# Two head pairs of an HGRN2 branch: from one loop per pair to one run of sixteen jobs

## The chip, the cores and the metric

The kernel runs on the eight cores of one Trainium2 chip. Each core runs the same program on its own tokens: cores 0 to 3 take one latent sequence of 2048 tokens each, cores 4 to 7 eight context sequences of 256 tokens each. The cores exchange nothing. The metric is the device time in microseconds of the slowest core.

## The reference

Two trunk layers, each with a token mixer of four branches and a feed-forward network. The stage that the change touches is branch B, a linear recurrence in both directions over the tokens, for four heads of 64 channels:

```
q, f_fw, f_bw, i, g = slices of (h @ w_in)          # 256 channels each
lf = logaddexp(log lb, log1p(-lb) + log_sigmoid(f)) # log of the forget gate
# per chunk of 32 tokens, bcum = cumsum of lf in the chunk:
scores  = (q * exp(bcum)) . (k * exp(-bcum)), lower triangle
o_intra = scores @ v
S_next  = exp(blast) * S + (k * exp(blast - bcum))^T v
o_inter = (q * exp(bcum)) @ S
o = o_fw + flip(o_bw)
o = o * rsqrt(mean(o*o, per head) + eps) * norm_g * silu(g)
```

It also returns the final state of each direction and head.

## The kernel before

Tokens stand along the free axis in four groups of 512 (`GT`), channels on the partitions. The four heads are two *head pairs* `p` of 128 channels. The stage sits between the first norm (`rms_to_h`) and the convolution branch, once per layer (lines 630 to 891). Its weights lie in three bf16 buffers loaded ahead: `BA0` (q and both forget gates of pair 0), `BA1` (the same of pair 1) and `BI` (input i and gate g of both pairs).

For each pair, one after the other (line 662):

- **The value projection** (lines 671 to 683): four groups of 32 matmuls of 128 columns write i, tokens on the partitions, into PSUM. ScalarE copies each group to `v_tm`. The groups alternate between two banks (`zbank`).
- **Eight jobs** (line 684): groups 0 to 3 forward (`dr` 0), then 3 to 0 backward (`dr` 1). A job has three parts. `prep` projects the forget gate and q (two runs of eight matmuls of 512 columns, both into bank `PB`), and makes gates, cumulative sums and exponentials in a chain that goes back and forth between ScalarE and VectorE. It changes ScalarE's function table twice (sigmoid, then logarithm and exponential). It ends in `qp`, `kp` and `kh`. `kv` turns `kh` tile by tile on TensorE, masks it on VectorE (`khT`, line 760), multiplies it with `v_tm` (line 765), and runs the state chunk by chunk: VectorE writes `Sbuf` (line 791), ScalarE its bf16 copy `Sbf` (line 795). At the end of every eight chunks the state goes out by two DMAs from `Sbuf`. `sc` makes the masked scores (lines 819, 822) and the output (lines 827, 833) in two PSUM banks, and adds it to `o_acc` (lines 840, 843).
- **Steps** (lines 846 to 850): first `prep(0)` alone, then in step k `prep(k+1)`, `kv(k)` and `sc(k-1)` together. Step 0 has no `sc`, step 7 no `prep`, step 8 only `sc(7)`. A *full step*, 1 to 6, has all three.
- **Post-processing** (lines 853 to 891): two generators make the mean square with one matmul per group (line 868), its inverse root on ScalarE (lines 870, 872) and the product with `o_acc` (line 874). Then two generators project g (eight matmuls a group), take Silu of it (line 884), and write `ob_out` (line 886). Here two banks and four tiles are in use.

Every engine runs its instructions in the order in which they were written. Within one step that order comes from a planner, `run_sched`: it takes the first of its generators whose next instruction could start, by its own estimate, without leaving its engine idle, else the one that could start soonest. `prep` stands first, then `kv`, then `sc`. The steps themselves are written one after another, so that no instruction of a step stands ahead of one of the step before on its engine. There is no wait for all engines between steps.

`S.op` and `S.dma` put in the waits that reads and writes of named tiles ask for. State transfers are issued by SyncE, weights by GpSimd. The load of the convolution's weights into the buffer of `BA0` (line 852) is written after the steps of pair 0. Its instruction waits only for the last reader of that buffer, the q projection of `prep(7)` of pair 0.

Of the kernel before, what the change touches and what calls it, by code (L numbers as in the profile page):

```python
# [7 lines left out]
BF16 = mybir.dt.bfloat16  # L8
AF = mybir.ActivationFunctionType
# [3 lines left out]
NT = 2048  # L13
# [326 lines left out]
def build_program(n_layers=L, taps=(), stop_after=None):  # L340
# [36 lines left out]
    def U(prefix):  # L377
        uid[0] += 1
        return f"{prefix}{uid[0]}"

    with ExitStack() as es0:
# [231 lines left out]
        for l in range(n_layers if stop_after != "prep" else 0):  # L613
          try:
            with ExitStack() as esl:
# [14 lines left out]
                with ExitStack() as es:  # L630
                    S.fence()
                    v_tm = T(es, U("v_tm"), [128, 16, 128], BF16)
                    o_acc = T(es, U("o_acc"), [128, NT])
# [4 lines left out]
                    kp32 = T(es, U("kp32"), [128, GT])  # L638
# [5 lines left out]
                    Sbuf = T(es, U("Sbuf"), [128, 16, 128])  # L644
# [17 lines left out]
                    for p in range(2):  # L662
                        cols1 = [OFF["q"] + p * 128, OFF["f_fw"] + p * 128, OFF["f_bw"] + p * 128]
                        cols2 = [OFF["i"] + p * 128, OFF["g"] + p * 128]
                        wA, kA = pre["BA0"] if p == 0 else pre["BA1"]
# [3 lines left out]
                        wi = lambda kc, p=p: ((2 * p) * 8 + kc) * 128  # L669
                        wg = lambda kc, p=p: ((2 * p + 1) * 8 + kc) * 128  # L670
                        for tq in range(4):
                            bank = zbank()
                            for ti in range(4):
                                tt = tq * 4 + ti
                                for kc in range(KC):
                                    op("pe", lambda e: e.matmul(ps[bank][:, ti * 128:(ti + 1) * 128],
                                                                lhsT=h[:, kc, tt * 128:(tt + 1) * 128],
                                                                rhs=wBb[:, wi(kc):wi(kc) + 128],
                                                                start=(kc == 0), stop=(kc == KC - 1)),
                                       reads=[kB, ("h", tq)], writes=[("ps", bank)])  # L680
                            op("act", lambda e: e.activation(out=v_tm[:, tq * 4:(tq + 1) * 4, :].rearrange("p a b -> p (a b)"),
                                                             in_=ps[bank][:], func=AF.Copy),
                               reads=[("ps", bank)], writes=[("v_tm", tq)])
                        jobs = [(0, g_) for g_ in (0, 1, 2, 3)] + [(1, g_) for g_ in (3, 2, 1, 0)]
# [13 lines left out]
                        def prep(k):  # L698
                            dr, g = jobs[k]
# [20 lines left out]
                            else:  # L720
# [10 lines left out]
                                     reads=[bbk], writes=["kp32"], aset="lnexp")  # L731
# [3 lines left out]
                                     reads=["kp32", "k_t"], writes=["kp32"])  # L735
                            tk[kp.name] = yield OP("act", lambda e: e.activation(out=kp[:], in_=kp32[:], func=AF.Copy),
                                                   reads=["kp32"], writes=[kp.name])
# [3 lines left out]
                                                   reads=["kp32", e1_t.name], writes=[kh.name])  # L741

                        def kv(k):
                            dr, g = jobs[k]
# [4 lines left out]
                            if dr not in chain:  # L749
                                chain[dr] = dict(Sprev=s0t[:, dr * 2 + p, :], Sprev_key=[("s0t", dr, p, 0), ("s0t", dr, p, 1)],  # L750
                                                 Sprev_b=s0b[:, dr * 2 + p, :], Sprev_bkey="s0b", Sprev_btok=s0b_tok, first=True)
                            cs = chain[dr]
                            tiles = [0, 1, 2, 3] if dr == 0 else [3, 2, 1, 0]
                            s_start[k] = {}
                            for ti in tiles:
# [8 lines left out]
                                for j in range(4):  # L764
                                    yield OP("pe", lambda e: e.matmul(ps[kvb][:, j * 128:(j + 1) * 128], lhsT=kt[:, j, :],  # L765
                                                                      rhs=v_tm[:, tt, :], start=True, stop=True),
                                             reads=[kt.name, ("v_tm", tt // 4)], writes=[("ps", kvb)], n=128)
                                chunks = [0, 1, 2, 3] if dr == 0 else [3, 2, 1, 0]
                                for j in chunks:
                                    c = tt * 4 + j  # L770
                                    seg_start = (c % 8 == 0) if dr == 0 else (c % 8 == 7)
                                    if seg_start and not cs["first"]:
# [16 lines left out]
                                    slot = ti * 4 + j  # L789
# [5 lines left out]
                                    tok_ = yield OP("act", lambda e: e.activation(out=Sbf[:, slot, :], in_=Sbuf[:, slot, :], func=AF.Copy),  # L795
                                                    reads=[("Sbuf", slot)], writes=[(Sbf.name, slot)], n=128)
                                    cs["Sprev_b"], cs["Sprev_bkey"], cs["Sprev_btok"] = Sbf[:, slot, :], (Sbf.name, slot), tok_
                            if k == NJ - 1 or jobs[k + 1][0] != dr:
# [5 lines left out]
                        def sc(k):  # L804
                            dr, g = jobs[k]
# [6 lines left out]
                            for ti in tiles:  # L812
# [11 lines left out]
                                for hh in range(2):  # L824
# [4 lines left out]
                                             reads=[(ptt.name, hh), ("v_tm", tt // 4)], writes=[("ps", ob)], n=128)  # L829
# [6 lines left out]
                            for hh in range(2):  # L836
                                hp = slice(64 * hh, 64 * hh + 64)
                                ob = obk[hh]
                                if dr == 0:
                                    yield OP("act", lambda e: e.activation(out=o_acc[hp, gs], in_=ps[ob][hp, :], func=AF.Copy),  # L840
                                             reads=[("ps", ob)], writes=[("o_acc", g, hh)])
                                else:
                                    yield OP("dve", lambda e: e.tensor_tensor(out=o_acc[hp, gs], in0=o_acc[hp, gs], in1=ps[ob][hp, :], op=ALU.add),
                                             reads=[("ps", ob), ("o_acc", g, hh)], writes=[("o_acc", g, hh)])
# [12 lines left out]
                        silk = ["kp32", e1s[0].name]  # L857
# [478 lines left out]
```

How the kernel before makes its waits and increments, by code:

```python
    def _wait(self, e, tok):  # L47
        key, val, sem = tok
        if key == e and e == "pe":
            return
        if self.seen[e].get(key, 0) >= val:
            return
        self.engs[e].wait_ge(sem, val)
        self.nwaits += 1
        self.seen[e][key] = val
# [52 lines left out]
    def op(self, e, fn, reads=(), writes=(), expect=(), dur=None, aset=None):  # L108
        reads, writes = self._flat(reads), self._flat(writes)
        for (k_, t_) in expect:
            assert self.lastw.get(k_) == t_, f"emission-order violation on {k_}"
        t0 = self.est_start(e, reads, writes, aset)
        if e == "act" and aset is not None:
            self.actset = aset
        if e == "pool":
            for t in getattr(self, "fence_toks", []):
                self._wait(e, t)
        self._deps(e, reads, writes)
        inst = fn(self.engs[e])
        self.cnt[e] += 1
        self.ninst += 1
        inst.then_inc(self.sem[e], 1)
        tok = (e, self.cnt[e], self.sem[e])
        self.efree[e] = t0 + (dur if dur is not None else {"pe": 0.25, "act": 0.6, "dve": 0.65, "pool": 1.2}.get(e, 0.5))
        self.tfin[(e, self.cnt[e])] = self.efree[e]
        self._commit(tok, reads, writes)
        return tok
# [1 line left out]
    def dma(self, e, out, in_, reads=(), writes=(), scoped=False, dma_us=None):  # L129
# [12 lines left out]
        for tk in self._dep_toks(reads, writes):  # L142
            t0 = max(t0, self.tfin.get((tk[0], tk[1]), 0.0))
        self.engs[e].dma_start(out=out, in_=in_).then_inc(self.dsems[i], 16)
        self.ninst += 1
```

## Time and profile before

| | |
|---|---|
| median of 3 runs | 3490.73 us (3490.39 to 3763.83) |
| profiled execution | 3488.44 us, its slowest core's span 3487.4 us |
| spans of the eight cores | 3459.7 to 3487.4 us |
| TensorE busy | 2562.9 us (73% of the span) |
| VectorE busy | 1694.8 us (49%) |
| ScalarE busy | 943.4 us (27%) |
| the HGRN2 stage, layer 0 | from 127.5 to about 547 us |
| the HGRN2 stage, layer 1 | from about 1827 to about 2239 us |

The profile is that of core 1, the slowest. Times within it count from the start of its span. A window gives the busy time of each engine in a stretch, and the share of TensorE's full clock that was granted there: 1.00 is 2.4 GHz and 0.50 is 1.2 GHz throughout, and what lies between is a mix of the two. In the chain of waits each piece is released by the piece before it, so its sum is the time that passed.

### The profile page before, as it was taken

To read this page: it belongs to the slowest core of one execution; us is meant where nothing else is said; L and a number is where in the kernel's file an instruction comes from. 1 tells how busy PE (TensorE), PEld (TensorE's weight loads), DVE (VectorE), ACT (ScalarE), POOL (GpSimd) and SP (SyncE) were. 2 spreads that over 40 slices of the span, in tenths; PEclk is the share of its full clock that TensorE was granted. 3 is DMA by queue.
4 is the path that set the end of the run, shared out by engine and by line. 5 is a ranking of instruction groups with operands and counts; after the bars stand their busy time and mean duration, and the time that the engine had idled before them with its cause. 6 is when DMAs were issued, how large, how long until landed. Compare 5 with 4: busy or idle time off the path is not lost.

```text
span 3487.4 us, 41438 instructions; the slowest of 8 cores (3459.7 to 3487.4 us)
## 1 busy us (share of the span) xinstructions
PE 2562.9 (73%) x13048; PEld 1168.1 (33%) x13048; DVE 1694.8 (49%) x2573; ACT 943.4 (27%) x1799; POOL 425.8 (12%) x433
## 2 busy tenths in 40 slices
PE   1466657853499959999956556695339996899995
PEld 0233323421144424444423333332114442344442
DVE  0465675756455551222245746595755555122124
ACT  1453542310122231101035455322012223110103
POOL 2300000001121041001050000000011104100103
PEclk9865668976699979999966676697669997999997
DMA  9000002808443105333420000100044320443433
GB/s 184 8 4 15 3 4 37 109 1 121 41 44 31 27 1 49 44 33 37 49 22 4 17 3 4 20 7 0 0 42 43 32 28 1 44 48 32 39 40 97
DMA packets 274821, 118.75 MB, mean 34 GB/s; under 512 B 206640, under 2 KB 266288, under 8 KB 274608
## 3 DMA queue, kind: packets, MB, share of 16 engines
q0 software_dynamic: 253584, 95.80, 25.2%
q1 hardware_dynamic: 21024, 20.30, 2.1%
q8 instruction: 111, 1.82, 0.2%
q14 instruction: 102, 0.84, 0.1%
HBM read 201.36 MB, written 10.49 MB: 61 GB/s over the span
## 4 chain that ended last, share of the span: by engine, by line
PE 68%; DVE 14%; issue 6%; DMA 5%; ACT 4%; POOL 3%; DVEq 0%; SPq 0%; ACTq 0%; POOLq 0%
PE ps L472 35%; PE ps L1274 9%; PE ps L694 6%; PE ps L1227 3%; DMA wp<-ada_w 3%; PE ps L1190 2%; DVE Sbuf L791 2%; DVE khT L760 2%; PE ps L972 2%; PE ps L970 2%; PE ps L974 2%; PE ps L765 1%; PE ps L833 1%; ACT h L596 1%; POOL sq L566 1%
## 5 line engine op out<-in xcount | busy, mean ns | idle before, releaser
L472 PE MATMUL ps<-h,wp 128*128 128x512 bf16 x5632 | 1292.3, 386 | 198.2 <-DVE uc_out L1082 59.1
L472 PEld LDWEIGHTS ps<-h,wp 128*128 128x128 bf16 x5632 | 551.1, 99 | 892.5 <-issue 269.3
L1259 DVE TENSOR_TENSOR act<-ps,sil 128x512 bf16<-128x512 f32 x176 | 121.8, 692 | 515.9 <-PE ps L472 475.0
L1274 PE MATMUL ps<-act,wp 128*128 128x512 bf16 x1408 | 304.5, 379 | 0.0
L1256 ACT ACTIVATE sil<-ps 128x512 f32<-128x512 f32 x176 | 105.1, 597 | 646.8 <-PE ps L472 646.8
L1202 ACT ACTIVATE sg<-ps 128x512 f32<-128x512 f32 x256 | 152.9, 597 | 397.0 <-PE ps L472 377.2
L694 PE MATMUL ps<-h,wp 128*128 128x512 bf16 x640 | 220.5, 509 | 27.7 <-DVE qp L732 16.1
L765 PE MATMUL ps<-v_tm,khT 128*128 128x128 bf16 x512 | 67.2, 275 | 201.5 <-DVE khT L760 201.4
L795 ACT ACTIVATE Sbf<-Sbuf 128x128 bf16<-128x128 f32 x512 | 156.6, 309 | 209.2 <-DVE Sbuf L791 178.8
L1277 DVE SCALAR_TENSOR_TENSOR x<-ps,mod,x 128x512 f32<-128x512 f32 x128 | 96.1, 751 | 207.7 <-PE ps L1274 207.7
L1274 PEld LDWEIGHTS ps<-act,wp 128*128 128x128 bf16 x1408 | 137.8, 98 | 166.1
L791 DVE SCALAR_TENSOR_TENSOR Sbuf<-Sbuf,e_t,ps 128x128 f32<-128x128 f32 x448 | 153.9, 343 | 74.5 <-PE ps L765 36.5
L144 POOL DMA_DIRECT2D wp<-w_in x92 | 81.2, 906 | 861.8 <-PE ps L694 258.2
L144 POOL DMA_DIRECT2D wp<-ffn_w x104 | 94.2, 912 | 727.1 <-PE ps L472 533.9
L568 PE MATMUL ps<-sq,cbf_sb 128*128 128x512 bf16 x160 | 80.7, 589 | 128.9 <-POOL sq L566 68.3
L581 DVE TENSOR_TENSOR ntmp<-x,rstd 128x512 f32<-128x512 f32 x160 | 129.0, 868 | 77.4 <-ACT rstd L573 74.1
L1205 DVE TENSOR_TENSOR pr<-ps,sg 128x512 f32<-128x512 f32 x128 | 88.6, 692 | 137.7 <-PE ps L472 135.5
L957 DVE SCALAR_TENSOR_TENSOR acc<-upad,cpk_sb,acc 128x2048 f32<-128x2048 f32 x60 | 141.1, 2351 | 5.7 <-DVE acc L957 0.5
L563 ACT ACTIVATE sq<-x 128x512 bf16<-128x512 f32 x60 | 35.6, 617 | 347.6 <-DVE x L1277 155.9
L566 POOL TENSOR_TENSOR sq<-x 128x512 bf16<-128x512 f32 x80 | 94.7, 1201 | 258.9 <-DVE x L1230 178.7
L827 PE MATMUL ps<-PT,v_tm 128*64 128x128 bf16 x256 | 70.2, 274 | 72.9 <-DVE PT L822 71.7
L694 PEld LDWEIGHTS ps<-h,wp 128*128 128x128 bf16 x640 | 74.7, 123 | 138.2 <-issue 109.1
(184 smaller groups left out, 2929.3 us busy)
## 6 DMA issues: line engine op xcount, KB each, us to landing
wp<-ada_w POOLq DMA_DIRECT2D x24, 1024.0 KB, 11.6
wp<-ffn_w POOLq DMA_DIRECT2D x88, 256.0 KB, 5.6
wp<-w_in POOLq DMA_DIRECT2D x84, 256.0 KB, 7.7
wp<-ffn_w POOLq DMA_DIRECT2D x16, 704.0 KB, 8.0
x<-xT SPq DMA_DIRECT2D x32, 256.0 KB, 22.1
yT<-ntmp SPq DMA_DIRECT2D x32, 256.0 KB, 3.3
wp<-w_in POOLq DMA_DIRECT2D x4, 1024.0 KB, 9.3
wp<-w_o POOLq DMA_DIRECT2D x4, 1024.0 KB, 9.4
```

The lines of the kernel that those rows point to most:

```text
L144: self.engs[e].dma_start(out=out, in_=in_).then_inc(self.dsems[i], 16)
L472: op("pe", lambda e: e.matmul(ps[bank][0:M, :], lhsT=lhsT, rhs=h[:, kc, g * GT:(g + 1) * GT], start=(kc == 0), stop=(kc == KC - 1)), reads ...
L566: yield OP(SQ_ENG[kc], lambda e: e.tensor_tensor(out=sqt[:], in0=xin, in1=xin, op=ALU.mult), reads=[("x", kc, g)], writes=[sqt.name])
L581: yield OP("dve", lambda e: e.tensor_tensor(out=tt[:], in0=x[:, kc, gs], in1=rt[:], op=ALU.mult), reads=[("x", kc, g), rt.name], writes=[t ...
L694: yield OP("pe", lambda e: e.matmul(ps[bank][:], lhsT=lhsT, rhs=h[:, kc, g * GT:(g + 1) * GT], start=(kc == 0), stop=(kc == KC - 1)), read ...
L791: yield OP("dve", lambda e: e.scalar_tensor_tensor(out=Sbuf[:, slot, :], in0=sp_ap, scalar=e1_t[:, dcol:dcol + 1], in1=ps[kvb][:, j * 128: ...
L795: tok_ = yield OP("act", lambda e: e.activation(out=Sbf[:, slot, :], in_=Sbuf[:, slot, :], func=AF.Copy), reads=[("Sbuf", slot)], writes=[ ...
L957: op("dve", lambda e: e.scalar_tensor_tensor(out=accv, in0=upad[:, :, k:k + 64], scalar=cp(f"caw{l}", k, 1), in1=accv, op0=ALU.mult, op1=A ...
L1202: op("act", lambda e: e.activation(out=sgt_[:], in_=ps[gb][:], func=AF.Sigmoid), reads=[("ps", gb)], writes=[sgt_.name])
L1256: op("act", lambda e: e.activation(out=st_[:], in_=ps[b1][:], func=AF.Silu), reads=[("ps", b1)], writes=[st_.name])
L1259: op("dve", lambda e: e.tensor_tensor(out=act[:, jj, gs], in0=ps[b2][:], in1=st_[:], op=ALU.mult), reads=[("ps", b2), st_.name], writes=[( ...
L1274: op("pe", lambda e: e.matmul(ps[bank][:], lhsT=wt[:, jj * 256 + nn * 128:jj * 256 + nn * 128 + 128], rhs=act[:, jj, gs], start=(jj == 0), ...
```

## The change

The loop over the head pairs becomes one run over sixteen jobs `(p, dr, g)`, eight of pair 0 and then eight of pair 1, with the same steps. So steps 7 and 8 of pair 0 and the first `prep` and step 0 of pair 1 are now steps like the others. `prep`, `kv` and `sc` take `p` from the job.

- The value projection becomes a generator `vt(p, tq)`, all in bank `PB`. The four groups of pair 0 run ahead of `prep(0)`. Those of pair 1 stand one each ahead of `prep` in steps 2 to 5, in the same generator.
- The post-processing of pair 0 becomes a generator `post_g(0, g)`, one group each ahead of `prep` in steps 9 to 12, in the same generator. It uses bank `PB` and the tiles `f_t`, `k_t` and `sqb`. Post-processing of pair 1 stays as it was.
- `v_tm` and `o_acc` are there twice. The state buffer `Sbuf` has 8 slots in place of 16, so that a slot is written again after 8 chunks.
- The load of the convolution's weights is written after all the steps.

```diff
-                    v_tm = T(es, U("v_tm"), [128, 16, 128], BF16)
-                    o_acc = T(es, U("o_acc"), [128, NT])
+                    v_tms = [T(es, U("v_tm"), [128, 16, 128], BF16) for _ in range(2)]
+                    o_accs = [T(es, U("o_acc"), [128, NT]) for _ in range(2)]
...
-                    Sbuf = T(es, U("Sbuf"), [128, 16, 128])
+                    NSL = 8
+                    Sbuf = T(es, U("Sbuf"), [128, NSL, 128])
...
-                    for p in range(2):
...
-                        for tq in range(4):
-                            bank = zbank()
+                        def vt(p, tq):
+                            wi = wis[p]
                             for ti in range(4):
                                 tt = tq * 4 + ti
                                 for kc in range(KC):
...
+                                    yield OP("pe", lambda e: e.matmul(ps[PB][:, ti * 128:(ti + 1) * 128], ...), n=128)
+                            yield OP("act", lambda e: e.activation(out=v_tms[p][...], in_=ps[PB][:], func=AF.Copy),
+                                     reads=[("ps", PB)], writes=[("v_tm", p, tq)])
+
-                        jobs = [(0, g_) for g_ in (0, 1, 2, 3)] + [(1, g_) for g_ in (3, 2, 1, 0)]
+                        jobs = [(p_, dr_, g_) for p_ in range(2) for (dr_, g_) in ((0, 0), (0, 1), (0, 2), (0, 3), (1, 3), (1, 2), (1, 1), (1, 0))]
...
-                                    slot = ti * 4 + j
+                                    slot = (ti * 4 + j) % NSL
+                                    slotf = ti * 4 + j
...
+                        def post_g(p, g):
+                            gs = slice(g * GT, (g + 1) * GT)
+                            o_acc = o_accs[p]
+                            okeys = [("o_acc", p, g, 0), ("o_acc", p, g, 1)]
+                            yield OP("act", lambda e: e.activation(out=sqb[:], in_=o_acc[:, gs], func=AF.Square), reads=okeys, writes=["sqb"])
+                            yield OP("pe", lambda e: e.matmul(ps[PB][:], lhsT=blk_bf, rhs=sqb[:], start=True, stop=True),
+                                     reads=["sqb", "cbf"], writes=[("ps", PB)], n=512)
+                            yield OP("act", lambda e: e.activation(out=f_t[:], in_=ps[PB][:], func=AF.Ln, bias=epsD, scale=1.0 / 64),
+                                     reads=[("ps", PB), "mpk"], writes=["f_t"], aset="lnexp")
+                            yield OP("act", lambda e: e.activation(out=f_t[:], in_=f_t[:], func=AF.Exp, scale=-0.5),
+                                     reads=["f_t"], writes=["f_t"], aset="lnexp")
+                            yield OP("dve", lambda e: e.tensor_tensor(out=f_t[:], in0=f_t[:], in1=o_acc[:, gs], op=ALU.mult),
+                                     reads=["f_t"] + okeys, writes=["f_t"])
+                            yield from zmm_g(PB, wBb, kB, wgs[p], g)
+                            yield OP("act", lambda e: e.activation(out=k_t[:], in_=ps[PB][:], func=AF.Silu),
+                                     reads=[("ps", PB)], writes=["k_t"], aset="silu")
+                            yield OP("dve", lambda e: e.scalar_tensor_tensor(out=ob_out[:, p, gs], in0=f_t[:], scalar=cp(f"hng{l}", p, 1), in1=k_t[:],
+                                                                             op0=ALU.mult, op1=ALU.mult),
+                                     reads=["f_t", "k_t", "cpk"], writes=[("ob_out", p, g)])
+
+                        def seq(*gens):
+                            for g_ in gens:
+                                if g_ is not None:
+                                    yield from g_
+
+                        run_sched(S, seq(vt(0, 0), vt(0, 1), vt(0, 2), vt(0, 3)))
                         run_sched(S, prep(0))
                         for step in range(NJ + 1):
-                            run_sched(S, prep(step + 1) if step + 1 < NJ else None,
+                            extra = []
+                            if 2 <= step <= 5:
+                                extra.append(vt(1, step - 2))
+                            if 9 <= step <= 12:
+                                extra.append(post_g(0, step - 9))
+                            run_sched(S, seq(*extra, prep(step + 1) if step + 1 < NJ else None),
                                       kv(step) if step < NJ else None,
                                       sc(step - 1) if step >= 1 else None)
-                        if p == 0:
-                            pre["A"] = wload(w_kc(w_in[l], 0, 512), 128, (8, 512), pin=True, buf=0)
+                        p = 1
+                        o_acc = o_accs[1]
+                        wg = wgs[1]
+                        pre["A"] = wload(w_kc(w_in[l], 0, 512), 128, (8, 512), pin=True, buf=0)
```

## Rows read from the trace of the kernel before

**Rows 1.** The view of the cores: span and mean granted TensorE clock.

```profile
core 1: 3487.4 us, clock 0.835
```

**Rows 2.** The page: granted clock in tenths, 40 slices of 87.2 us.

```profile
PEclk9865668976699979999966676697669997999997
```

**Rows 3.** Windows: us, busy (count) PE, PEld, DVE, ACT, POOL, clock, DMA share, GB/s.

```profile
169.00:297.00 128.00, 82.56 (x504) 42.84 (x504) 87.26 (x224) 67.87 (x155) 0.95 (x1) 0.59 0.07 12
378.00:501.00 123.00, 76.70 (x504) 40.55 (x504) 87.65 (x225) 67.89 (x155) 0.00 (x0) 0.65 0.02 4
1865.00:1988.20 123.20, 76.96 (x504) 40.74 (x504) 86.99 (x225) 67.96 (x155) 0.95 (x1) 0.67 0.07 13
2066.00:2190.00 124.00, 77.51 (x504) 41.08 (x504) 86.89 (x225) 68.14 (x155) 0.00 (x0) 0.65 0.02 4
297.00:378.00 81.00, 46.55 (x332) 25.74 (x332) 38.16 (x89) 35.85 (x75) 0.00 (x0) 0.63 0.01 3
1988.20:2066.00 77.80, 43.01 (x332) 24.90 (x332) 37.73 (x87) 35.36 (x72) 0.00 (x0) 0.70 0.01 3
```

**Rows 4.** Chain of waits inside one step: start us, us, what.

```profile
227.65 3.41 PE ps L694 x8
231.28 0.70 DVE khT L760
```

**Rows 5.** Windows over single steps, columns as in rows 3.

```profile
272.50:297.00 24.50, 15.65 (x84) 7.80 (x84) 16.28 (x41) 11.07 (x26) 0.95 (x1) 0.50 0.30 46
297.00:319.80 22.80, 9.56 (x74) 6.07 (x74) 15.27 (x44) 7.94 (x27) 0.00 (x0) 0.50 0.02 4
...
480.00:501.00 21.00, 12.05 (x84) 6.51 (x84) 15.90 (x40) 10.66 (x25) 0.00 (x0) 0.74 0.02 5
501.00:522.00 21.00, 9.56 (x74) 6.08 (x74) 13.94 (x40) 7.45 (x24) 0.00 (x0) 0.50 0.02 4
...
1948.80:1967.30 18.50, 11.98 (x84) 6.54 (x84) 13.72 (x35) 9.47 (x21) 0.00 (x0) 0.78 0.02 5
```

**Rows 6.** Timeline between the head pairs of layer 0: start us, us, instruction.

```profile
337.66 1.28 ACT L884 ACT_TABLE_LOAD   x1 [1.99 <-PE ps L694]
...
338.95 0.60 ACT L884 ACTIVATE kp<-ps 128x512 f32<-128x512 f32 x1
...
343.14 7.31 PE L676 MATMUL ps<-wp,h 128*128 128x128 bf16 x128
...
345.19 0.60 ACT L681 ACTIVATE v_tm<-ps 128x512 bf16<-128x512 f32 x1 [1.08 <-PE ps L676]
...
350.29 1.89 PE L694 MATMUL ps<-h,wp 128*128 128x512 bf16 x8
...
360.94 0.69 DVE L738 TENSOR_TENSOR kh<-kp,e_t 128x512 bf16<-128x512 f32 x1
```

**Rows 7.** Timeline at the start of the first head pair of layer 0.

```profile
136.27 5.36 PE L676 MATMUL ps<-wp,h 128*128 128x128 bf16 x64 [3.77 <-ACT v_tm L681]
```

**Rows 8.** Timeline of one preparation inside a full step, first and last instruction.

```profile
378.99 3.62 PE L694 MATMUL ps<-h,wp 128*128 128x512 bf16 x8
...
394.15 0.68 DVE L738 TENSOR_TENSOR kh<-kp,e_t 128x512 bf16<-128x512 f32 x1
```

**Rows 9.** Timeline of the first post-processing of head pair 0, layer 0.

```profile
328.61 0.62 ACT L866 ACTIVATE sqb<-o_acc 128x512 bf16<-128x512 f32 x1
...
329.51 0.58 PE L868 MATMUL ps<-sqb,cbf_sb 128*128 128x512 bf16 x1 [1.59 <-ACT sqb L866]
...
330.19 0.69 ACT L870 ACTIVATE f_t<-ps,mpk_sb 128x512 f32<-128x512 f32 x1 [0.45 <-PE ps L868]
```

**Rows 10.** Transfers issued in the stage of layer 0: KB each, us to landing.

```profile
st<-Sbuf SPq DMA_DIRECT2D x64, 16.0 KB, 1.8
wp<-w_in POOLq DMA_DIRECT2D x1, 1024.0 KB, 8.6
```

**Rows 11.** The state transfers by tile: issue time on SyncE in ns, min/median/max.

```profile
L144 SPq DMA_DIRECT2D st<-Sbuf x128: 466/497/1063, 165.1 to 2213.5; - x128
```

More of the change, by code:

```diff
@@ L661, in build_program @@
                     KVB = (1, 4)
-                    for p in range(2):
-                        cols1 = [OFF["q"] + p * 128, OFF["f_fw"] + p * 128, OFF["f_bw"] + p * 128]
-                        cols2 = [OFF["i"] + p * 128, OFF["g"] + p * 128]
-                        wA, kA = pre["BA0"] if p == 0 else pre["BA1"]
+                    for _flat in range(1):
+                        wAs = [pre["BA0"], pre["BA1"]]
                         wBb, kB = pre["BI"]
@@ L675, in build_program @@
                                 for kc in range(KC):
[L676 to L683, printed above, removed]
-                        jobs = [(0, g_) for g_ in (0, 1, 2, 3)] + [(1, g_) for g_ in (3, 2, 1, 0)]
+                                    yield OP("pe", lambda e: e.matmul(ps[PB][:, ti * 128:(ti + 1) * 128],
+                                                                      lhsT=h[:, kc, tt * 128:(tt + 1) * 128],
+                                                                      rhs=wBb[:, wi(kc):wi(kc) + 128],
+                                                                      start=(kc == 0), stop=(kc == KC - 1)),
+                                             reads=[kB, ("h", tq)], writes=[("ps", PB)], n=128)
+                            yield OP("act", lambda e: e.activation(out=v_tms[p][:, tq * 4:(tq + 1) * 4, :].rearrange("p a b -> p (a b)"),
+                                                                   in_=ps[PB][:], func=AF.Copy),
+                                     reads=[("ps", PB)], writes=[("v_tm", p, tq)])
+                        jobs = [(p_, dr_, g_) for p_ in range(2) for (dr_, g_) in ((0, 0), (0, 1), (0, 2), (0, 3), (1, 3), (1, 2), (1, 1), (1, 0))]
                         NJ = len(jobs)
@@ L766, in kv @@
                                                                       rhs=v_tm[:, tt, :], start=True, stop=True),
-                                             reads=[kt.name, ("v_tm", tt // 4)], writes=[("ps", kvb)], n=128)
+                                             reads=[kt.name, ("v_tm", p, tt // 4)], writes=[("ps", kvb)], n=128)
                                 chunks = [0, 1, 2, 3] if dr == 0 else [3, 2, 1, 0]
@@ L804, in sc @@
                         def sc(k):
-                            dr, g = jobs[k]
+                            p, dr, g = jobs[k]
+                            v_tm, o_acc = v_tms[p], o_accs[p]
                             qp, kp = qps[k % 3], kps[k % 3]
@@ L828, in sc @@
                                                                       start=True, stop=False),
-                                             reads=[(ptt.name, hh), ("v_tm", tt // 4)], writes=[("ps", ob)], n=128)
+                                             reads=[(ptt.name, hh), ("v_tm", p, tt // 4)], writes=[("ps", ob)], n=128)
                                     for j in range(4):
@@ L874, in post_stat @@
                                 ptok2[g] = yield OP("dve", lambda e: e.tensor_tensor(out=rg[:], in0=rg[:], in1=o_acc[:, gs], op=ALU.mult),
[L875 removed]
+                                                    reads=[rgk, ("o_acc", p, g, 0), ("o_acc", p, g, 1)], writes=[rgk])
                         def post_gate(th):
```

43 lines of the change are left out of this document (22 added, 21 removed).

## The prediction

> **What bounds the kernel now.** I first read the view of the cores: the slowest spans 3487.4 us at a mean granted clock of 0.835 [rows 1]. The page then shows where the clock is lost: slices 3 to 6 and around 22 to 25, the two HGRN2 stages, stand at tenths of 5 to 7, most others at 9 [rows 2]. So I cut these stages into windows. Twenty-four full steps (a preparation, a state run and a score part together) take 128.0, 123.0, 123.2 and 124.0 us by sixes, 498.2 us or 20.8 us each [rows 3]. VectorE, the busiest engine beside TensorE, works 87 of 125 us in them: no engine is full, and what the reader should see is a chain that changes engines. The chain of waits inside one step shows it: a projection of eight matmuls blocks TensorE for 3.41 us, and VectorE's masked copy `khT` of 0.70 us, whose input stands behind that block, starts only then [rows 4].
>
> How full is a step, then? Compare a step with a preparation to the next one without: 24.5 against 22.8 us, and 21.0 against 21.0 us, although the preparation brings 6.1 us of TensorE in the first pair [rows 5]. A preparation costs a step 0 to 1.7 us. The state run and the scores set the step's length, and preparation fits in their gaps. That is the row that speaks for putting more work there.
>
> The transitions between the pairs are the loss: from the end of `prep(7)` of pair 0 to the end of `prep(1)` of pair 1 pass 81.0 us in layer 0 and 77.8 us in layer 1 [rows 3], with step 7, step 8, post-processing, value projection, `prep(0)` and step 0 in a row.
>
> **What is removed.** The two transitions become two full steps each. Together that is 81.0 + 77.8 - 4 x 20.8 = 75.6 us, with the standalone post-processing and value projection of pair 1 or 0 inside that sum; what they cost in their new places follows. Replacing by the mean step is a choice; the bounds are four steps at 18.5 and at 24.5 us, 74 and 98 us, so 61 to 85 us.
>
> **First value projection, now in one bank.** With two banks, 128 matmuls run without a break in 7.31 us, 1.83 us a group [rows 6]; at the start of layer 0 a group took 2.68 [rows 7]. In one bank each group also waits for ScalarE's copy of 0.60 us [rows 6] and two hand-offs of about 0.1: 3.2 us over four groups. At the start ScalarE waits for the initial state, and TensorE then has one group done in place of two: up to another 2.7. Between 3.2 and 5.9 us I take 4.7, as the second part is partly overlapped: 9.4 us in two layers.
>
> **Value projection of pair 1, in steps 2 to 5.** The floor is the preparation's own price, 0 us a step [rows 5]. The ceiling is that it lies wholly ahead of the chain: 32 matmuls of 128 columns at the lower clock, a quarter of 3.62 / 8 = 0.45 us each [rows 8], or 3.6 us, and a copy with hand-offs, 0.8: 4.4 us. I take 2, near the floor's row, which is the same engines in the same generator, but not at it, because it makes the preparation's chain longer: eight times, 16 us.
>
> **Post-processing of pair 0, in steps 9 to 12.** It is one chain until bank `PB` is free: square 0.62, matmul 0.58, logarithm 0.69 [rows 9], g projection 1.89 [rows 6] to 3.62 [rows 8], table load 1.28, Silu 0.60 [rows 6], and some 0.6 of hand-offs: 6.3 to 8.0 us. The last product runs beside the forget gate's projection. A preparation takes 11.3 us alone (350.29 to 361.63) [rows 6] and 15.8 us in a step (378.99 to 394.83) [rows 8]. A full step of 20.8 us leaves 5.0 us in which no preparation runs; I count half of it as unavoidable, since TensorE still finishes the step before. A step with post-processing then needs 2.5 + 8.0 + 11.3 to 15.8: 21.8 to 26.3 us against 20.8. The ceiling is 10 us a step, the 8.0 stretched by contention like a preparation (some 1.3 times); the floor is 0. I take 4.5: state run and scores end early in such a step, so much of the preparation runs alone. Eight times, 36 us.
>
> The table loads in that chain: a load of 1.28 us starts at 337.66, and its function starts at 338.95, so nothing stands between [rows 6]. The Trainium skill, page "ScalarE: Activation LUTs", section "What ACT_TABLE_LOAD costs", gives about 2.66 us for a switch, with a drain of 1.38. By the page the change would cost eight more drains, an estimated 11 us more; by this row none, and the row decides.
>
> **Edits that I cost at nothing.** The convolution's weights still wait only for the last reader of their buffer, so their load (8.6 us to land [rows 10]) starts where it did; if it started only after the last step, 17 us of post-processing of pair 1 would cover it. Halving `Sbuf`: eight chunks are half a step, about 10 us, and within it two issues of 0.5 us on SyncE [rows 11] and a landing of 1.8 us [rows 10] must pass; if they did not, VectorE would wait, and the state run behind it. The second `v_tm` and `o_acc` add no instruction.
>
> **Sum.** -75.6 + 9.4 + 16 + 36 = -14.2 us. The profiled execution took 3488.4, so 3474; it lies 2.3 us under the median of the runs, so I forecast **3476 us**.
>
> **Rivals.** (a) *The extra work is free, and lifts the clock.* In steps at a granted 0.74 to 0.78 a step takes 18.5 to 21.0 us, at 0.50 up to 24.5 [rows 5]. The dense stretch of value projection ended in a projection of 1.89 us, the upper level of 2.4 GHz, where the loaded one took 3.62, the lower of 1.2 [rows 6, 8]. If the added matmuls keep the upper level longer, they pay for themselves: value projection 0, post-processing 1.0 a step (21.8 less 20.8) or 8 us, with the first projection 9.4: -58 us, 3432; with 2 us gained in eight steps, 3416. Against it: the post-processing's handovers to ScalarE leave TensorE idle between its blocks. The Trainium skill, page "TensorE: Matmul & The Clock Gate", Part 1, says that activity releases the throttle; it stands on the side of this rival.
>
> (b) *One bank becomes the bound, and the kernel is slower.* All additions share `PB` and one generator with preparation. If that chain, not state run and scores, sets steps 2 to 5 and 9 to 12, both ceilings hold: 8 x 4.4 + 8 x 10 + 9.4 = 125 us against 75.6, +49: 3540. It decides from the point at which the sixteen loaded steps cost more than (75.6 - 9.4) / 16 = 4.1 us each on average. For it: the 21.8 to 26.3 us above. Against: preparation in a step now has room.
>
> (c) *The state run waits for its DMAs* through the shorter `Sbuf`. Each microsecond of wait at 56 segment ends is 56 us: 3532 for one. Against: 10 us of room for 2.8.
>
> (d) *The work does not interleave*, as the planner writes post-processing after the other parts. That gives the times of (b).
>
> **How the numbers follow.** Forecast 0.57, at 3445 to 3505 (value projection 0.5 to 3.5 us a step, post-processing 2 to 6.5), (a) 0.21, (b) with (d) 0.18, (c) 0.04. The range 3428 to 3522 takes in the forecast's own range, over half of (a) and the near part of (b). Two per cent, 70 us, is about what a measurement of this kernel can tell from no change. Faster than 3421 needs (a) with its clock gain and the high bound of the saving: 0.06. Slower than 3560 needs (b) beyond its ceilings, or (c): 0.03. Within: 0.91.
>
> **What would show it.** Windows of the sixteen-job run: steps 7 and 8 should take 18 to 25 us each, steps 2 to 5 about 23, steps 9 to 12 about 25, and the transition work should be gone between them. Step 9 to 12 at 21 us shows (a), at 30 (b). The granted clock of the stage stays at 0.6 to 0.7 by my forecast; 0.8 shows (a). VectorE waiting for a DMA before line 791 shows (c). I am wrong in mechanism if steps without additions change by more than 2 us, or if another stage moves.

## The result and the profile after

The changed kernel takes **3598.76 us** (median of 8 runs, 3597.41 to 3600.15), the kernel before 3488.01 in the same comparison. The ratio is 1.0321 [1.031, 1.0333], about 110 us slower. The forecast was 3476 us, with a range that ended at 3522. The comparisons here and below leave out runs in which a die of the chip ran at a lower clock; for e5, e6, e10 and e11 that left one run of the kernel before, 3488.2 us, so their times stand without an interval.

The view of the cores of the changed kernel: the slowest one, which the rows below follow.

```profile
core 0: 3598.6 us, clock 0.824
```

It was 3487.4 at 0.835 [rows 1]. The page's clock line of the changed kernel, 40 slices of 90 us:

```profile
PEclk9965556977599988999977666698759998899997
```

The two HGRN2 stages (slices 3 to 7 and 22 to 26) still stand at 5 to 7, as in [rows 2]; the low slices behind them (9 to 11, 29 and 30) belong to other stages, and are low before the change too. So I cut the two stages again. Windows of the changed kernel, columns as in [rows 3]: steps 2 to 5 (value projection of pair 1 added), steps 6 to 8 (nothing added; the old transition falls here), steps 9 to 12 (post-processing of pair 0 added), all of layer 0; then steps 2 to 5 and 9 to 12 of layer 1. I cut a step from one preparation's last ScalarE copy `kp` to the next one's.

```profile
190.70:315.20 124.50, 66.51 (x477) 41.11 (x478) 66.44 (x162) 53.11 (x120) 0.00 (x0) 0.62 0.01 3
315.20:379.70 64.50, 43.45 (x241) 21.46 (x238) 41.26 (x103) 29.03 (x63) 0.95 (x1) 0.53 0.14 19
379.70:516.20 136.50, 78.05 (x385) 35.63 (x386) 69.23 (x168) 65.05 (x138) 0.00 (x0) 0.55 0.01 3
1951.90:2075.00 123.10, 66.22 (x477) 40.93 (x478) 66.36 (x163) 53.08 (x120) 0.00 (x0) 0.62 0.01 3
2131.10:2265.60 134.50, 74.26 (x385) 34.23 (x386) 69.24 (x169) 65.06 (x139) 0.00 (x0) 0.63 0.01 3
```

Three unloaded steps take 64.5 us, 21.5 each, about the mean of before, 20.8 [rows 3]: the transitions are gone, as intended. But a step with value projection takes 31 us, and one with post-processing 34. TensorE is busy 0.53 to 0.57 of them (66.51 of 124.50, 78.05 of 136.50), where the full steps of before had 0.62 to 0.65 (76.70 of 123.00, 82.56 of 128.00 [rows 3]). There is more work in these steps, and still more idle time.

Where that idle time lies shows the timeline of one such step, step 3 of the changed kernel, from one `kp` to the next. The columns are start, duration, instruction, and in brackets the idle time before it and what ended it.

```profile
224.10 0.63 ACT L738 ACTIVATE kp<-kp32t 128x512 bf16<-128x512 f32 x1 [1.25 <-DVE kp32t L736]
...
226.94 0.60 ACT L681 ACTIVATE v_tm<-ps 128x512 bf16<-128x512 f32 x1 [2.21 <-PE ps L676]
...
227.96 1.90 PE L695 MATMUL ps<-h,wp 128*128 128x512 bf16 x8
...
235.45 1.06 ACT L799 ACTIVATE Sbf<-Sbuf 128x128 bf16<-128x128 f32 x4
...
243.58 0.31 ACT L799 ACTIVATE Sbf<-Sbuf 128x128 bf16<-128x128 f32 x1 [0.35 <-DVE Sbuf L795]
243.91 1.28 ACT L708 ACT_TABLE_LOAD   x1
245.20 0.60 ACT L708 ACTIVATE f_t<-ps 128x512 f32<-128x512 f32 x1
...
245.94 3.57 PE L695 MATMUL ps<-h,wp 128*128 128x512 bf16 x8 [4.73 <-ACT f_t L708]
...
247.06 1.28 ACT L716 ACT_TABLE_LOAD   x1 [1.26 <-DVE k_t L714]
...
249.09 1.23 DVE L717 TENSOR_TENSOR_SCAN b_t<-mpk_sb,f_t 128x512 f32<-128x512 f32 x1 [2.10 <-ACT f_t L716]
...
254.12 0.69 DVE L740 TENSOR_TENSOR kh<-kp32t,e_t 128x512 bf16<-128x512 f32 x1
```

Read it from the ScalarE lines (ACT). The group of the value projection is copied to `v_tm` at 226.94, the forget gate's projection is done by 229.9 (227.96 + 1.90), and its sigmoid on ScalarE (line 708) could start then. It starts at 245.20, behind its table load, and behind the last of the sixteen state copies (`Sbf`, line 799) of the step. From there the whole remaining chain of the preparation runs, 10.2 us to the next `kp`. What else runs in that time is shown by the window over it (same kernel and columns as above); the second row is the same stretch of step 11.

```profile
243.90:254.10 10.20, 4.33 (x16) 1.69 (x17) 4.87 (x7) 4.94 (x6) 0.00 (x0) 0.50 0.01 3
472.10:482.30 10.20, 3.79 (x10) 1.15 (x10) 4.87 (x7) 5.00 (x7) 0.00 (x0) 0.50 0.01 3
```

In 10.2 us TensorE is busy 4.33, and 3.57 of that is the preparation's own q projection (245.94). State run and scores of the step are finished; the other matmuls in the window are the first of the next step. **The preparation is no longer hidden; it stands at the end of the step, alone.** Step 11 shows the same with post-processing (timeline of ScalarE in the changed kernel):

```profile
451.38 0.69 ACT L858 ACTIVATE f_t<-ps,mpk_sb 128x512 f32<-128x512 f32 x1 [1.23 <-PE ps L856]
...
457.80 1.28 ACT L865 ACT_TABLE_LOAD   x1 [2.61 <-PE ps L695]
...
471.85 0.31 ACT L799 ACTIVATE Sbf<-Sbuf 128x128 bf16<-128x128 f32 x1 [0.35 <-DVE Sbuf L795]
472.17 1.28 ACT L708 ACT_TABLE_LOAD   x1
...
475.33 1.28 ACT L716 ACT_TABLE_LOAD   x1 [1.26 <-DVE k_t L714]
...
482.38 0.63 ACT L738 ACTIVATE kp<-kp32t 128x512 bf16<-128x512 f32 x1 [0.97 <-DVE kp32t L736]
```

The post-processing itself (451.38, Silu's table at 457.80) is early. It is the preparation's sigmoid and logarithm (472.17, 475.33) that come behind the last state copy (471.85).

**Why they come last (theory T).** ScalarE runs in written order, and the planner writes it. In its estimate of a start (lines 104, 105) it adds 1.3 us to an instruction that changes ScalarE's table, and it takes an instruction at once only if that leaves its engine no idle time by its estimates. So a sigmoid is never "at once"; it is taken only when neither the state run nor the scores have anything that starts sooner. Once the preparation has missed its place at the beginning of the step, both have such a thing until near their end. Unloaded, its two projections stand first in the step and the sigmoid gets in ahead of all state copies, the logarithm behind four. With a group of other work ahead in its generator, it does not. The count, from the order of ScalarE's instructions (the same in both layers), of the state copies of a step that stand ahead of its sigmoid and of its logarithm, of 16 (e1 is the first experiment, below):

```
                                   sigmoid   logarithm
e1 (nothing added), each step         0          4
changed kernel, steps 2 and 5         4         16
changed kernel, steps 3 and 4        16         16
changed kernel, steps 9 to 12        16         16
```

### The profile page after: what moved, and what is told of

Read it like the earlier page. It is cut to its first block, busy times and chain, and to the rows that moved or that the text cites. A ratio compares the mean times of both kernels' runs of the same rounds, so it can differ in the third digit from the quotient of the medians.

```text
span 3598.6 us, 41536 instructions; the slowest of 8 cores (3578.9 to 3598.6 us)
## 1 busy us (share of the span) xinstructions
PE 2604.8 (72%) x13048; PEld 1189.6 (33%) x13048; DVE 1704.6 (47%) x2573; ACT 953.1 (26%) x1805; POOL 428.3 (12%) x433
## 3 DMA queue, kind: packets, MB, share of 16 engines
q0 software_dynamic: 253584, 95.80, 23.5%
## 4 chain that ended last, share of the span: by engine, by line
PE 66%; DVE 14%; issue 6%; ACT 5%; DMA 5%; POOL 3%; DVEq 0%; SPq 0%; ACTq 0%; POOLq 0%
PE ps L472 34%; PE ps L1312 8%; PE ps L695 5%; PE ps L1265 3%; DMA wp<-ada_w 3%; DVE Sbuf L795 2%; PE ps L1228 2%; PE ps L838 2%; PE ps L1010 2%; DVE khT L763 2%; PE ps L1008 2%; PE ps L1012 2%; PE ps L768 2%; PE ps L676 1%; PE ps L832 1%
## 5 line engine op out<-in xcount | busy, mean ns | idle before, releaser
L472 PE MATMUL ps<-h,wp 128*128 128x512 bf16 x5632 | 1298.3, 387 | 195.1 <-DVE uc_out L1120 59.1
L695 PE MATMUL ps<-h,wp 128*128 128x512 bf16 x640 | 236.5, 538 | 104.0 <-ACT f_t L708 57.4
L763 DVE TENSOR_TENSOR khT<-pst,mpk_sb 128x512 bf16<-128x512 bf16 x128 | 87.8, 686 | 58.4 <-PE pst L760 57.5
```

The source lines that it names most:

```text
L472: op("pe", lambda e: e.matmul(ps[bank][0:M, :], lhsT=lhsT, rhs=h[:, kc, g * GT:(g + 1) * GT], start=(kc == 0), stop=(kc == KC - 1)), reads ...
L695: yield OP("pe", lambda e: e.matmul(ps[bank][:], lhsT=lhsT, rhs=h[:, kc, g * GT:(g + 1) * GT], start=(kc == 0), stop=(kc == KC - 1)), read ...
L763: yield OP("dve", lambda e: e.tensor_tensor(out=kt[:], in0=apx(pst[:, ti * 128:ti * 128 + 1], [[0, 4], [1, 128]]), in1=apx(mp("cmask"), [[ ...
```

## Experiments

The rival to T throughout is R: the added work itself is too long for the one chain through bank `PB`, in any order. C, where an expectation names it, is a cost of the flat run itself or of the smaller state buffer (the prediction's (c)). The indented passages were written before the run that they stand with. The code is abridged.

**e1: the flat run alone.** Nothing is added to the steps; both value projections run ahead in two banks, both post-processings behind.

```diff
-run_sched(S, seq(vt(0, 0), vt(0, 1), vt(0, 2), vt(0, 3)))
+run_sched(S, seq(*[vt(p_, tq_, zbank()) for p_ in range(2) for tq_ in range(4)]))
-    if 2 <= step <= 5:  extra.append(vt(1, step - 2))
-    if 9 <= step <= 12: extra.append(post_g(0, step - 9))
...
+for p in range(2):   # around the post-processing behind the loop
```

> The sixteen-job run alone: both value projections dense and in two banks ahead of it, both post-processings in their old two-generator form behind it, Sbuf with 8 slots. T (the planner's surcharge of 1.3 us for a change of ScalarE's table pushes the preparation behind the state run in the loaded steps, and its tail runs uncovered): no step is loaded here, so only the fill and drain of one pair goes: about 15 us a layer, 3458 us (3445 to 3470). C (the flat run or the 8-slot Sbuf costs by itself): 3500 us or more, with steps above 22 us.

Measured: 3449.46 us, ratio 0.9884 [0.9867, 0.9901]; about 40 us faster than before. Windows of e1, columns as above: steps 2 to 5 and 9 to 12 of both layers, and last a stretch inside step 2 from the sigmoid to the next `kp`.

```profile
192.80:277.10 84.30, 53.84 (x341) 28.20 (x341) 58.33 (x151) 46.70 (x107) 0.00 (x0) 0.64 0.02 4
341.40:422.30 80.90, 48.42 (x341) 26.48 (x341) 58.66 (x154) 48.30 (x113) 0.00 (x0) 0.71 0.02 5
1868.90:1957.80 88.90, 59.70 (x341) 30.42 (x341) 58.28 (x151) 46.47 (x106) 0.00 (x0) 0.54 0.02 4
2021.10:2101.60 80.50, 48.29 (x341) 26.43 (x341) 58.60 (x154) 48.34 (x112) 0.00 (x0) 0.71 0.02 5
202.10:213.40 11.30, 8.76 (x63) 4.69 (x60) 7.67 (x22) 6.64 (x16) 0.00 (x0) 0.65 0.00 1
```

The first four are the steps without additions, 20.1 to 22.2 us each; the longest are those at the lowest granted clock, 0.54. The changed kernel's loaded steps are longer by 40.2, 34.2, 55.6 and 54.0 us. ScalarE in step 2 (timeline of e1):

```profile
200.87 1.28 ACT L708 ACT_TABLE_LOAD   x1 [1.06 <-PE pst L760]
202.16 0.60 ACT L708 ACTIVATE f_t<-ps 128x512 f32<-128x512 f32 x1
...
206.14 1.28 ACT L716 ACT_TABLE_LOAD   x1
...
209.76 0.76 ACT L799 ACTIVATE Sbf<-Sbuf 128x128 bf16<-128x128 f32 x2 [1.70 <-DVE Sbuf L795]
...
213.46 0.63 ACT L738 ACTIVATE kp<-kp32t 128x512 bf16<-128x512 f32 x1
```

The copies up to the sigmoid are the last of the step before; this step's own sixteen all stand behind it (four ahead of the logarithm, more from 209.76 on). From the table load to `kp` the chain takes 12.6 us, longer than the changed kernel's 10.2. But it is covered: in the stretch from the sigmoid on TensorE has 63 instructions, where the changed kernel's had 16.

**e2 and e3: one addition at a time.** e2 is the changed kernel without `post_g(0)` in the steps (it runs behind, in the old form), e3 without `vt(1)` (both value projections ahead, two banks).

```diff
-    if 9 <= step <= 12: extra.append(post_g(0, step - 9))   # e2
-    if 2 <= step <= 5:  extra.append(vt(1, step - 2))       # e3
```

> The changed kernel with only the post-processing of pair 0 taken out of the steps (it runs behind the loop in its old form). T: steps 2 to 5 still take 30 to 33 us, as the sigmoid and logarithm stand behind the state copies; 3458 + 8 x 10.3 - 14 + 16 for the first projection in one bank: about 3542 us. R (one bank: the added work lengthens the preparation's chain by its own length, whatever the order): 8 x 4.4 in place of 8 x 10.3, about 3495 us.

> The changed kernel with only the value projections taken out of the steps (both dense and in two banks ahead of the loop); the post-processing of pair 0 stays in steps 9 to 12. T: steps 9 to 12 still take 29 to 40 us, 13 us a step more than a flat one: 3458 + 8 x 13.3 - 32, about 3532 us. R: 8 us a step at most, about 3490 us.

Measured: e2 3535.79, ratio 1.0125 [1.0105, 1.0145]; e3 3528.13, 1.0108 [1.0091, 1.0126]. Each addition is paid by itself, +86 and +79 us over e1; together they would make 3614, and the changed kernel has 3599. The windows of steps 2 to 5 and 9 to 12 (one kernel each) show that a group's price hardly depends on the other (124.50 and 134.50 us, in the changed kernel 124.50 and 136.50):

```profile
195.50:320.00 124.50, 66.54 (x477) 41.17 (x478) 66.42 (x162) 53.12 (x120) 0.00 (x0) 0.62 0.01 3
381.70:470.70 89.00, 58.10 (x341) 29.81 (x341) 58.56 (x154) 48.51 (x112) 0.00 (x0) 0.56 0.02 4
```

```profile
193.00:277.30 84.30, 53.91 (x341) 28.21 (x341) 58.21 (x151) 46.61 (x107) 0.00 (x0) 0.64 0.02 4
341.60:476.10 134.50, 74.65 (x385) 34.57 (x386) 69.19 (x168) 65.27 (x139) 0.00 (x0) 0.60 0.01 3
```

These rows also bound a second rival, that the loaded steps are long because TensorE's clock is low in them. Steps 9 to 12 of e2 have no addition and the same instructions as those of e1 (341 matmuls), with as many state copies ahead of sigmoid and logarithm. They take 89.00 us at a granted clock of 0.56, against 80.90 at 0.71. So a clock lower by that much costs some 8 us in four steps, where the additions cost 34 to 56.

**e4: the same instructions in another order.** The planner's surcharge is zero within the stage; nothing else differs from the changed kernel.

```diff
-            t += 1.3
+            t += getattr(self, "swpen", 1.3)   # S.swpen = 0.0 ahead of the steps, 1.3 behind the stage
```

> The changed kernel with the same instructions in another order: in this stage the planner's surcharge for a change of ScalarE's table is 0 in place of 1.3 us, so that sigmoid and logarithm stand ahead of most state copies. T: the preparation's tail is covered again, steps 2 to 5 take 22 to 25 us and steps 9 to 12 24 to 28 us, together 3460 to 3510 us. R: the chain through one bank is as long as before, 3570 us or more.

Measured: 3517.51, ratio 1.0075 [1.0055, 1.0095]. That lies 8 us above T's range, and 52 below R's bound: 81 of the 149 us between e1 and the changed kernel come back by order alone (the stage has 37 table loads a layer in both).

**e5: the same in the kernel before.** Steps without additions should show whether the surcharge costs something there too.

> The kernel before with the planner's surcharge at 0 in this stage: the control of e4. There the steps without added work took some 0.9 us more than those of e1, with 24 such steps in the kernel before. T: the surcharge does no harm in unloaded steps, and taking it away costs about 20 us: 3500 to 3515 us. If taking it away were a gain in itself, 3460 us or less, e4 would not speak for T.

Measured: 3553 to 3564 us against 3488: slower by about 67, and I had expected 12 to 27. A miss: in unloaded steps the surcharge is useful. Steps 2 to 5 of pair 0 in layer 0 of e5:

```profile
190.20:283.90 93.70, 59.31 (x348) 31.42 (x349) 59.16 (x154) 46.91 (x107) 0.00 (x0) 0.55 0.02 4
```

That is 23.4 us a step; the same four take 85.7 in the kernel before. On ScalarE the logarithm stands ahead of all sixteen state copies there, where it stood behind four. So earlier is not always better, and T holds for loaded steps only; that this place of the logarithm is what costs was not tested by itself. e4's unloaded steps have the same order, so its remainder over e1 is in part what they lose.

**e11: surcharge zero in the eight loaded steps alone.**

```diff
+    S.swpen = 0.0 if extra else 1.3      # per step, with e4's line in the planner
```

> The changed kernel with the surcharge at 0 in the eight loaded steps alone, 1.3 in the others. It splits what is left of e4 over e1, 68 us. T with the added work's own price: unloaded steps as in e1, loaded ones as in e4 (23.2 and 28.2 us): 3449 + 8 x 2.1 - 14 + 16 + 8 x 8.2 - 32 = 3500 us. If it comes out near 3517, the price lies in the loaded steps alone; near 3470, e4's rest was the order of the unloaded ones.

Measured: 3495.3 to 3499.8, as expected; 103 of the 149 us come back. Windows of e11, steps 2 to 5 and 9 to 12:

```profile
191.20:280.90 89.70, 56.55 (x460) 38.97 (x464) 57.42 (x148) 47.66 (x109) 0.00 (x0) 0.73 0.02 4
351.90:459.20 107.30, 60.88 (x378) 32.18 (x386) 65.67 (x165) 61.13 (x135) 0.00 (x0) 0.69 0.02 4
```

Against e1 (84.30, 80.90) four groups of value projection now cost 5.4 us and four of post-processing 26.4. In the changed kernel that is 40.2 and 55.6. The clock rose with the shorter steps, 0.73 and 0.69 against 0.62 and 0.55; what of the gain is the clock and what the order was not separated, but by e2's row the clock is worth some 8 us in four steps. Single cores differ in clock, too: steps 2 to 5 of e1 take 82.8 to 89.0 us over the eight cores in layer 1. So here are the medians over the cores, each cut at its own `kp`: value projection costs 6.7 us in both layers in e11, 41.7 and 40.2 in the changed kernel; post-processing 26.4 and 23.5 in e11, 55.3 and 50.8 in the changed kernel.

**e6: the added work behind the preparation in its generator.**

```diff
-    run_sched(S, seq(*extra, prep(step + 1) ...), kv(step), sc(step - 1))
+    run_sched(S, seq(prep(step + 1) ..., *extra), kv(step), sc(step - 1))
```

> The changed kernel with the added work behind the preparation in its generator in place of ahead of it; surcharge 1.3 as it was. In the written order the sigmoid then stands ahead of all sixteen state copies of steps 3 to 5 and the logarithm behind four, as in unloaded steps. In steps 10 to 12 both still stand behind 4 and 16, since the post-processing of the step before runs over into them. T: steps 3 to 5 take 22 to 25 us, steps 10 to 12 still 29 to 34: about 3449 + 8 x 2.5 - 14 + 16 + 79 = 3550 us. R: position matters little, steps 2 to 5 stay at 29 or more and the time at 3590.

Measured: 3532.8, 17 us better than expected. Windows of e6, steps 3 to 6 (the preparations behind the added value projections) and 10 to 13:

```profile
211.00:296.50 85.50, 58.98 (x462) 37.69 (x464) 60.95 (x155) 46.66 (x109) 0.95 (x1) 0.74 0.08 14
361.30:499.40 138.10, 72.94 (x380) 34.66 (x386) 69.55 (x167) 64.02 (x132) 0.00 (x0) 0.57 0.01 3
```

Value projection behind the preparation is cheap, 85.50 us for four steps that take 84.50 in e1. Post-processing is not, 138.10, steps 10 to 12 above all (36.0, 36.8 and 36.6). There the post-processing ran alone at the end of a step. The next preparation needs the same bank `PB`, so it began behind it, and its logarithm stood behind all sixteen copies again. The place in the generator alone thus decides over value projection's price, against R, and moves that of post-processing on.

**e12 and e13: towards a better kernel.** e12 is e1 with `vt(1)` in steps 2 to 5, behind the preparation. e13 adds that the statistics of pair 1 are made beside the gates of pair 0 behind the loop.

```diff
-run_sched(S, seq(*[vt(p_, tq_, zbank()) for p_ in range(2) for tq_ in range(4)]))
+run_sched(S, seq(*[vt(0, tq_, zbank()) for tq_ in range(4)]))   # vt(1): seq(prep(...), vt(1, step - 2))
...
+run_sched(S, post_gate(0, 0), post_gate(0, 1), post_stat(1, 0), post_stat(1, 1))   # e13 only
```

> The flat run of e1 with the value projection of pair 1 placed in steps 2 to 5 again, but behind the preparation in its generator; that of pair 0 stays dense and in two banks, both post-processings stay behind the loop. T (what is added costs little if it does not push the preparation behind the state run): steps 2 to 5 stay at 20 to 23 us, the dense projection of pair 1 (7.2 us a layer) goes: 3441 us (3432 to 3450). R (one bank): 3449 + 8 x 3 or more, 3473 us.

> e12 with the root mean squares of pair 1 written beside the gates of pair 0 behind the loop, results in place in o_acc. T: the planner puts the logarithms ahead of the Silus, since a table change is surcharged; the gates' projections wait for free banks meanwhile. 0 to 8 us under e12, 3433 to 3441 us; no theory is at stake, it is the fastest version that the runs point to.

Measured: e12 3451.5, ratio 0.9885 [0.9866, 0.9904]; e13 3455.11, 0.9893 [0.9876, 0.991]. Both miss and equal e1. Steps 2 to 5 of e12, layer 0 and layer 1:

```profile
187.40:277.30 89.90, 64.75 (x438) 39.23 (x443) 58.42 (x151) 47.87 (x109) 0.00 (x0) 0.59 0.02 4
1860.20:1946.70 86.50, 60.23 (x438) 36.84 (x443) 58.16 (x151) 47.76 (x109) 0.00 (x0) 0.68 0.02 4
```

That is 5.6 us more than e1's in layer 0 and 2.4 less in layer 1, at other clocks than e1's 0.64 and 0.54. The medians over the eight cores are clearer: 89.9 and 88.7 us, in e1 82.9 in both layers. So the projections cost 6 to 7 us in these steps, about the 7.3 us that the 128 matmuls take in a row [rows 6]: a step in good order is not free either. No version is faster than the flat run alone.

**e10: eight slots in the kernel before** (`Sbuf` of 16 to 8, `slot = (ti * 4 + j) % 8`).

> The kernel before with 8 slots of Sbuf in place of 16, nothing else. T: no wait for the state DMAs, 3491 us, the same within 0.3%. C: 56 segment ends that wait, from 20 us up, 3510 or more.

Measured: 3485.1 to 3496.8, no change. Rival (c) is out. In the changed kernel the state transfers land in the same 1.8 us as in [rows 10], and no wait ahead of a write to `Sbuf` ended with a DMA.

**e14: e1 with the first value projection in one bank.**

```diff
-run_sched(S, seq(*[vt(p_, tq_, zbank()) for p_ in range(2) for tq_ in range(4)]))
+run_sched(S, seq(*[vt(0, tq_) for tq_ in range(4)], *[vt(1, tq_, zbank()) for tq_ in range(4)]))
```

> e1 with one difference: the four groups of the value projection of pair 0 go into one bank, as in the changed kernel; the four of pair 1 stay dense in two banks behind them. It prices that term alone. The prediction gave 4.7 us a layer, so 3449.5 + 9.4 = 3459. The start of the stage in the two traces gives 8.4 us a layer (the first matmul of the preparation moved from 13.9 to 22.3 us behind the first value projection), so 3449.5 + 16.8 = 3466. The second dense projection behind it should run at 57 ns a matmul as before if the slow bursts of the one bank come from their breaks; if its first 64 or more matmuls also take 112 ns, the bursts do not come from the breaks alone.

Measured: 3466.39, ratio 0.9935 [0.9918, 0.9953]; 17 us over e1, as the traces had it, not 9.4. TensorE at the start of the stage in e14, layer 0 (core 5, the slowest):

```profile
136.58 3.57 PE L676 MATMUL ps<-wp,h 128*128 128x128 bf16 x32 [5.67 <-ACT v_tm L681]
140.99 3.57 PE L676 MATMUL ps<-wp,h 128*128 128x128 bf16 x32 [0.84 <-ACT v_tm L681]
145.40 3.57 PE L676 MATMUL ps<-wp,h 128*128 128x128 bf16 x32 [0.84 <-ACT v_tm L681]
149.81 7.31 PE L676 MATMUL ps<-wp,h 128*128 128x128 bf16 x128 [0.84 <-ACT v_tm L681]
156.95 1.89 PE L695 MATMUL ps<-h,wp 128*128 128x512 bf16 x8
```

## Why the prediction was wrong

Its sum, term by term; measured are differences of windows and steps, of both layers together.

| term | forecast | bounds | measured | from |
|---|---|---|---|---|
| transitions become steps, with standalone value projection and post-processing gone | -75.6 | -85 to -61 | -84 | e1 some -40; 2 x 7.3 [rows 6]; 2 x 14.5 (328.61 to 343.14) [rows 6, 9] |
| first value projection in one bank | +9.4 | 6.4 to 11.8 | +17 | e14 less e1 |
| value projection of pair 1 in steps | +16 | 0 to 35 | +74 | 40.2 + 34.2 |
| post-processing of pair 0 in steps | +36 | 0 to 80 | +110 | 55.6 + 54.0 |
| all other steps | 0 | | -10 | step lengths, after less e1 |
| sum | -14 | | +107 | whole kernels: +110 |

The +74 holds e1's 88.90 us at a clock of 0.54; by the medians over the cores given with e11, the two additions cost 82 and 106.

**The saving held**, and at the better end of its bounds.

**The step that failed is the price of the added work in a step**, 2 and 4.5 us by choice, 4.4 and 10 as ceilings; measured were 8.6 to 10.1 and 13.5 to 13.9 (10.0 to 10.4 and 12.7 to 13.8 by the medians). The ceilings were wrong, not only the choice. They said: at worst, the added work lies wholly ahead of the chain and adds its own length. That takes the preparation behind it as covered as before. But the added work pushes the preparation's table changes past the last place at which the planner would take them, and then 10.2 us of preparation lose their cover, whatever the addition's own length. A value projection group of 3.6 us cost 10 for that reason. The row on which the choice rested, that a preparation costs a step 0 to 1.7 us [rows 5], was read as room in the step. It holds for a preparation that stands first. Its lower end, 0, is also not a matter of the work alone: it compares a step at a granted clock of 0.74 with one at 0.50. (The ceiling of 10 has a slip, too: a preparation stretches from 11.3 to 15.8 us, by 1.4 and not 1.3, which gives 11.2.) Order alone (e4, e11) brings back up to 103 of 149 us. With the better order (e11) four groups cost 5.4 and 26.4 us in layer 0, 6.7 and 26.4 by the medians, and these do lie within the forecast's bounds (4 x 4.4 and 4 x 10): the bounds held for the work itself, not for its place.

**The first projection** was bounded by waits alone, 3.2 to 5.9 us a layer. What was missing is that TensorE then stayed at its lower clock for longer (last section).

**Rival (a)**, that the work is free and lifts the clock, is refuted for this order: steps 2 to 5 have 0.62 against e1's 0.64 in layer 0, steps 9 to 12 0.55 against 0.71. In layer 1 steps 2 to 5 rise, 0.62 against 0.54, and are 34 us longer all the same. Where the order is good (e11) the loaded steps do have the higher clock, 0.73 against 0.64 for value projection, and are still 5.4 us longer. **(b)** put the end on the right side, but with ceilings that were some 70 us too low (184 measured, 115 allowed). The loaded steps of 31 and 34 us are past the 30 at which the prediction would have seen (b), but the reason is another: e11 runs the same work through the same bank in 22.4 and 26.8 us a step. Whether the bank's chain is what is left of post-processing's price there was not tested. **(d)** is the nearest: the planner does write one part behind the others. It is the preparation, though, not the post-processing, and the prediction gave (d) the times of (b) without looking at how the planner picks. The planner's surcharge stood in the code and was not priced. **(c)** fell with e10.

The table loads cost what [rows 6] say: in step 3 the load takes 1.28 from 243.91 and its function starts at 245.20. The Trainium skill, page "ScalarE: Activation LUTs", section "What ACT_TABLE_LOAD costs", adds a drain of 1.38 us to a switch; the trace again has none ahead of the load (the copy before it ends at 243.89) or behind it, so the measurement decides. There are also fewer added loads than the eight that the prediction counted: 37 a layer in the stage against 34 before, since the standalone post-processing of pair 0 had one of its own. What a table change costs here is its place in the order.

## What to carry to other kernels

Work added to a step costs what it displaces, not what it lasts: before adding it, follow the instruction that now stands behind it, and ask by which rule the planner will place that, above all one that the planner taxes. A ceiling made of the added work's own length is none. And when a change joins a restructuring with additions, run the restructuring alone: here it was 1.2% faster than the kernel before, and with the additions 3.2% slower than that.

## What the runs showed of the hardware

The value projection in one bank runs in bursts of 32 matmuls of 128 columns, with breaks of 0.84 us. In e14's rows above each burst takes 3.57 us, 112 ns a matmul; the 128 matmuls behind them in two banks take 7.31 us, 57 ns each, after the same break. That is the granted clock. On that core the trace has no record of the clock ahead of 149.0 us, so the slow bursts of layer 0 have none (a window shows 1.00 where there is no record). In layer 1 it has one. Windows over the second, third and fourth burst and over the dense run there, the columns being us, TensorE busy (count), granted clock, DMA share and GB/s, of the lines of the value projection alone:

```profile
1823.00:1826.60 3.60, 3.53 (x32) 0.50 0.00 0
1827.40:1831.00 3.60, 3.54 (x32) 0.50 0.00 0
1831.80:1835.40 3.60, 3.54 (x32) 0.53 0.02 5
1836.20:1843.50 7.30, 7.28 (x128) 1.00 0.01 2
```

The bursts run at 0.50, 1.2 GHz, and the dense run at 1.00, 2.4 GHz; the clock rose at the end of the fourth burst. Ahead of the first burst TensorE had stood idle for 12.1 us. Neither the one bank nor the break makes a burst slow: in layer 0 of core 0 of the same run the clock rose at the end of the third burst, and the fourth, in the same bank and behind the same 0.84 us, takes 1.95 us at 1.00.

```profile
141.30:144.60 3.30, 3.28 (x32) 0.50 0.00 0
145.70:147.70 2.00, 1.95 (x32) 1.00 0.00 0
```

With two banks (e1) the stage begins at the lower clock as well: on its slowest core the first 64 matmuls take 5.46 us, 85 ns each, and the 192 behind them 10.88, 57 ns each. So one bank costs its waits, and up to three more bursts of 3.57 us in place of 1.95.

The Trainium skill, page "TensorE: Matmul & The Clock Gate", Part 1, says that a throttled clock is the default and that activity releases it. The rows agree: 0.50 after the idle time, 1.00 once the projection has run for some bursts.
